# A convolution scratch laid out by channel group: windows of 96 positions, inputs loaded in halves

### What is the reference?

```python
h = rms_norm(x, norm_g) * (1 + scale) + shift          # scale, shift, gate from c
a, a_glu, a_gate, u, v, b_gate = split(h @ w_in)       # six parts of 1024 columns
# group A
a = a * sigmoid(a_glu)
a = depthwise_conv(a, conv_w, width=31, centred) + conv_b
y_a = silu(layer_norm(a, ln_g, ln_b)) * silu(a_gate)
# group B, in chunks of 128 positions, 8 heads
y_b = u * (w_s @ layer_norm(v) + b_s) * silu(b_gate)
x = x + gate * (concat(y_a, y_b) @ w_out)
return rms_norm(x, final_g)
```

### Which lines change?

A window yields 96 results instead of 98, so there are 43 windows instead of 42. `C_d` becomes [chunk, position in window, window x channel], so a partition's part of a stored chunk is one run of 43 x 128 elements; before, it was 42 separate pieces of 128. A `Ct` load becomes two transfers, whose pieces are 128 elements (before: one transfer with rows of 1024). A chunk's `Gw` load becomes two transfers, of 21 and 22 windows; for the chunks from 2 on, the first is issued where the whole load was, after the 4th group of the chunk before, and the second after its 8th group. The buffers behind `Gw` move by 512 bytes.

```diff
-WIN = 98
-TLEAD = 97
+WIN = 96
+TLEAD = 95
...
-    C_d = nc.dram_tensor("conv_scratch", [WIN * NW, D], BF16)
+    C_d = nc.dram_tensor("conv_scratch", [NB, WIN, NW * CCH], BF16)
...
-            def load_Gw(ch):
-                if ch == 0:
+            def load_Gw(ch, part):
+                if ch == 0 and part == 0:
...
-                if ch >= 2:
+                if ch >= 2 and part == 0:
                     sp.wait_ge(st_C[ch % 2], 16 * (ch // 2))
-                sp.dma_start(out=Gw[:, ch % 2, :, :],
-                             in_=bass.AP(G_d, ch * CCH, [[D, 128], [WIN * D, NW], [1, CCH]])
+                w0, w1 = ((0, NW // 2), (NW // 2, NW))[part]
+                sp.dma_start(out=Gw[:, ch % 2, w0:w1, :],
+                             in_=bass.AP(G_d, w0 * WIN * D + ch * CCH, [[D, 128], [WIN * D, w1 - w0], [1, CCH]])
                              ).then_inc(ld_Gw[ch % 2], 16)
...
             def store_C(ch):
                 sp.wait_ge(s_cev, GPC * (ch + 1))
-                sp.dma_start(out=bass.AP(C_d, (NW - 1) * WIN * D + ch * CCH, [[D, WIN], [-WIN * D, NW], [1, CCH]]),
-                             in_=Gw[0:WIN, ch % 2, :, :]).then_inc(st_C[ch % 2], 16)
+                sp.dma_start(out=C_d.ap()[ch], in_=Gw[0:WIN, ch % 2, :, :].rearrange("p w c -> p (w c)")
+                             ).then_inc(st_C[ch % 2], 16)
...
-                r0 = NW * WIN - (t + 1) * 128
-                sp.dma_start(out=Ct[:, t % 4, :], in_=C_d.ap()[r0:r0 + 128, :]).then_inc(ld_C[t % 4], 16)
+                p0 = 0
+                while p0 < 128:
+                    w, pos = divmod(t * 128 + 127 - p0, WIN)
+                    np_ = min(pos + 1, 128 - p0)
+                    sp.dma_start(out=Ct[p0:p0 + np_, t % 4, :].rearrange("p (h c) -> p h c", c=CCH),
+                                 in_=bass.AP(C_d, (WIN - 1 - pos) * NW * CCH + w * CCH,
+                                             [[NW * CCH, np_], [WIN * NW * CCH, NB], [1, CCH]])
+                                 ).then_inc(ld_C[t % 4], 16)
+                    p0 += np_
...
-                    if k % GPC == GPU - 1 and 1 <= ch < NB - 1:
-                        load_Gw(ch + 1)
+                    if k % GPC in (GPU - 1, 2 * GPU - 1) and 1 <= ch < NB - 1:
+                        load_Gw(ch + 1, k % GPC // GPU)
...
                     if k % GPC == 0:
-                        ac.wait_ge(ld_Gw[ch % 2], 16 * (ch // 2 + 1))
+                        ac.wait_ge(ld_Gw[ch % 2], 32 * (ch // 2 + 1))
```

More of the change, by code:

```diff
@@ L191, in build_program @@
         fgmat = put("fgmat", [128, D], F32)
+        at[0] = max(at[0], FG0 + 2 * NGP * CG * NW)
         cb = put("cb", [128, D], F32)
@@ L236, in build_program @@
         Gw = put("Gw", [128, 2, NW, CCH], BF16, OV + 24576)
+        GE = OV + 24576 + 4 * NW * CCH
         Gp = put("Gp", [128, NGP, CG, NW], BF16, FG0)
[L238 to L242, removed]
+        vhat = put("vhat", [128, 4, D], BF16, GE)
+        ub = put("ub", [128, 8, TB], BF16, GE + 8192)
+        tt = put("tt", [128, 2, TB], BF16, GE + 16384)
+        sgb = put("sgb", [128, 2, TB], BF16, GE + 18432)
+        wstg = put("wstg", [128, 2, D], F32, GE + 20480)
         Ct = put("Ct", [128, 4, D], BF16, OV)
@@ L246, in build_program @@
         sact = put("sact", [128, 2, 8, 256], BF16, OV + 16384)
-        sga = [put("sga0", [128, 8, TB], BF16, OV + 24576), put("sga1", [128, 8, TB], BF16, OV + 35328)]
+        sga = [put("sga0", [128, 8, TB], BF16, OV + 24576), put("sga1", [128, 8, TB], BF16, OV + 24576 + 2 * NW * CCH)]
         xres = put("xres", [128, 4, D], F32, WB0)
@@ L250, in build_program @@
         junk3 = put("junk3", [128, D], BF16, WB0 + 40960)
-        assert OV + 74752 <= nc.sbuf_usable_end
+        assert max(OV + 74752, GE + 28672) <= nc.sbuf_usable_end
         V_NORM_G, V_CLN_G, V_CLN_B, V_SLN_G, V_SLN_B, V_BSHIFT, V_BSCALE = range(7)
@@ L497, in sync_prog @@
                     load_T((n - 60) // 2)
-            load_Gw(0)
+            load_Gw(0, 0)
+            load_Gw(0, 1)
             load_T(2)
             load_hT(1)
-            load_Gw(1)
+            load_Gw(1, 0)
+            load_Gw(1, 1)
             def conv_dmas(slot):
@@ L1024, in c_stats @@
                 sl = t % 2
-                ve.wait_ge(ld_C[t % 4], 16 * (t // 4 + 1))
+                ve.wait_ge(ld_C[t % 4], 32 * (t // 4 + 1))
                 for u in range(2):
```

### What does the profiler show before the change?

How to read it: one execution, slowest core, us unless ns; L and a number is a source line. 1 busy time by engine, 2 the same in 40 slices (tenths; PEclk the granted TensorE clock), 3 DMA queues, 4 the chain that set the end, 5 groups by cost and what they waited for, 6 DMA issues and landing times.

```text
span 1045.5 us, 17730 instructions; the slowest of 8 cores (1036.6 to 1045.5 us)
## 1 busy us (share of the span) xinstructions
PE 972.5 (93%) x5821; PEld 481.7 (46%) x5928; DVE 552.1 (53%) x1046; ACT 409.7 (39%) x707; POOL 119.7 (11%) x189
## 2 busy tenths in 40 slices
PE   0589999999999989899999999989999999999996
PEld 0334444444445545455555554444444444444442
DVE  4653345444337747466666756653643735437243
ACT  1152444444335526263535442245244252442411
POOL 1010011112100101010100000010211212112011
PEclk9999999999999989999999999989999999999998
DMA  8996789998878879889989654353446344463241
GB/s 264 315 265 181 223 201 211 226 226 195 190 194 252 202 216 223 250 257 218 263 201 275 183 165 108 120 180 143 161 165 220 139 162 164 172 229 122 101 161 80
DMA packets 132416, 204.49 MB, mean 196 GB/s; under 512 B 82230, under 2 KB 90422, under 8 KB 125160
## 3 DMA queue, kind: packets, MB, share of 16 engines
q1 hardware_dynamic: 123368, 178.19, 56.7%
q0 software_dynamic: 8960, 25.17, 10.5%
HBM read 160.99 MB, written 50.74 MB: 203 GB/s over the span
## 4 chain that ended last, share of the span: by engine, by line
PE 83%; DMA 8%; DVE 2%; SPq 2%; issue 2%; ACT 1%; POOL 0%; DVEq 0%; POOLq 0%; ACTq 0%
PE ps L686 27%; PE ps L733 21%; PE ps L665 20%; PE ps L775 9%; DMA sb_T<-taps_scratch 3%; PE ps L678 2%; DMA sb_ada<-w_ada 2%; DMA sb_ada<-w_in 2%; SPq L415 2%; PE ps L713 1%; PE ps L651 1%; PE ps L695 1%; DMA conv_scratch<-sb_Gw 1%; ACT sb_junk L815 0%; DVE sb_cst L1027 0%
## 5 line engine op out<-in xcount | busy, mean ns | idle before, releaser
L665 PE MATMUL ps<-sb_wa,sb_hT 128*128 128x512 bf16 x999 | 225.6, 383 | 7.9 <-DVE sb_wa L946 4.1
L686 PE MATMUL ps<-sb_hT,sb_wb 128*128 128x512 bf16 x992 | 228.9, 383 | 1.7
L665 PEld LDWEIGHTS ps<-sb_wa,sb_hT 128*128 128x128 bf16 x1024 | 100.2, 99 | 127.6 <-issue 13.5
L686 PEld LDWEIGHTS ps<-sb_hT,sb_wb 128*128 128x128 bf16 x1024 | 98.3, 99 | 108.9 <-issue 4.7
L733 PE MATMUL ps<-sb_wout,sb_ybt 128*128 128x512 bf16 x510 | 120.7, 379 | 0.1
L733 PE MATMUL ps<-sb_wout,sb_sga 128*128 128x512 bf16 x490 | 118.7, 379 | 1.2
L686 PE MATMUL ps<-sb_hT,sb_wg 128*128 128x512 bf16 x503 | 113.3, 384 | 0.6 <-issue 0.2
L775 PE MATMUL ps<-sb_wb,sb_hT 128*128 128x512 bf16 x495 | 112.2, 379 | 1.0
L989 DVE SCALAR_TENSOR_TENSOR sb_Gt<-sb_th,ps 128x512 bf16<-128x512 bf16 x64 | 43.9, 686 | 107.2 <-ACT sb_th L833 107.2
L909 ACT ACTIVATE sb_sgb<-ps 128x512 bf16<-128x512 f32 x64 | 38.2, 596 | 147.9 <-PE ps L686 147.9
L843 ACT ACTIVATE sb_Gp<-sb_Gw 128x336 bf16<-128x336 bf16 x128 | 94.2, 776 | 2.8 <-DMA sb_Gw<-glu_scratch 2.8
(11 more groups left out here) (70 smaller groups left out, 871.0 us busy)
## 6 DMA issues: line engine op xcount, KB each, us to landing
sb_T<-taps_scratch SPq DMA_DIRECT2D x32, 1024.0 KB, 11.0
sb_xt<-x SPq DMA_DIRECT2D x32, 512.0 KB, 9.2
sb_hT<-hT_scratch SPq DMA_DIRECT2D x16, 1024.0 KB, 8.6
sb_xres<-x SPq DMA_DIRECT2D x32, 512.0 KB, 3.5
out<-sb_xres POOLq DMA_DIRECT2D x32, 512.0 KB, 3.0
sb_Gw<-glu_scratch SPq DMA_DIRECT2D x8, 1344.0 KB, 14.1
conv_scratch<-sb_Gw SPq DMA_DIRECT2D x8, 1029.0 KB
sb_ada<-w_ada SPq DMA_DIRECT2D x16, 512.0 KB, 8.5
```

Of the source, the lines that this page charges most:

```text
L665: mm = pe.matmul(ps[:, bs[s], :], lhsT=hT[:, (t // 4) % 2, j, (t % 4) * 128:(t % 4) * 128 + 128], rhs=wa[:, s, j, 512 * u:512 * u + 512], ...
L686: mm = pe.matmul(ps[:, b, :], lhsT=w[:, j, c * 128:(c + 1) * 128], rhs=hT[:, n % 2, j, :], start=(j == 0), stop=(j == KD - 1))
```

### How long did it take before?

| what | number |
|---|---|
| time, median of 3 runs | 1045.98 us (1045.19 to 1068.79) |
| profiled execution, its own time | 1047.08 us |
| its span, slowest core (of 1036.6 to 1045.5) | 1045.5 us |
| TensorE busy | 972.5 us, 93% |
| VectorE / ScalarE busy | 552.1 us / 409.7 us |
| DMA packets under 512 B, of all | 82230 of 132416 |
| `Gw` load: KB of the 8, us from issue to landing | 1344.0 KB, 14.1 (median) |
| `Ct` load: KB of the 32, us from issue to landing | 256.0 KB, 8.2 (median) |

### Faster or slower?

New time over old: 1.0035, so close to no change.

The kernel after the change takes 1048.77 us (median of 7 runs, 1047.67 to 1050.0) against 1045.98 us before: ratio 1.0035, 95% interval 1.002 to 1.0049. It is slower by 0.35%, some 3.7 us. The ratio compares the fast runs of each kernel alone, and the median of those before is 1045.1 us.

The account below looks back on a forecast made before the run. In the middle stage, TensorE's tap waits (about 9 us) and the lower clock beside them (4 us) set a ceiling near 13 us. Sum: 1046 - 12 + 4 = 1038 us, range 1029 to 1050.

Parts of the forecast that it names:

- The tap waits: Middle stage: TensorE waits 9.1 us in four waits for the tap matrices; most of the 9 us expected to go.
- gain of 12 us: Middle stage: expected from most of the 9 us of tap waits and some of the clock's 4 us.
- The 4 us: Second half of inputs, four groups later: some 10 us left in the dense v part, ScalarE may wait; 4 us lost.
- strongest way to end slower: Second half of inputs lands late in two or three chunks, about 5 us each, tap waits stay: about 1056 us.
- The store: Store of a chunk, 12.72 us in 256-byte pieces, ahead of late tap loads: about half with one run per partition.
- The clock: Two middle-stage stretches with tap waits, granted clock 0.95 and 0.94: costs about 4 us, some of it expected back.
- small pieces: Last stage: its loads take over the small pieces, where DMA engines have room and results are fetched well ahead.
- The 43rd window: Extra window: makes the copies and evictions about 1/42 longer, off the path.

### Why was the prediction wrong?

**The main cause.** The loss comes from the second half of the input load, which goes out four groups later than the whole load did. With the late half alone, on the old layout, the kernel took 1.0057 times the time of before (1.0038 to 1.0075). With the new windows and layout alone, both halves going out together, it took 0.9982 times that time (0.9969 to 0.9996). The product of the two, 1.0039, is close to the whole change (1.0035, 1.002 to 1.0049). Four more groups of delay gave 1.0424. In the trace of the slowest core the price is TensorE's wait for the copies of the inputs: 11.1 us after the change, 1.6 us before.

**The tap waits.** The prediction held that most of TensorE's 9.1 us of waits for the tap matrices would go. They went entirely, on all eight cores. The reason is the split: with it alone on the old layout the tap waits were gone on seven of eight cores and 0.5 us on the eighth, with the layout alone 3.1 to 8.3 us stayed. The tap load that took 24.25 us to land before took 15.1 us after the change, and it landed 4.5 us before TensorE would have needed it.

**The step that failed.** The prediction expected a gain of 12 us from the tap waits and the clock, put 4 us against it for the second half coming late, and so forecast 1038 us. The 4 us were the term that failed. TensorE's wait for the copies of the inputs was 11.1 us instead of 1.6, so the term was 9.5 us of waiting before any clock, and it ate the 9.1 us of tap waits that went. The reasoning was right in kind: after the eighth group little time is left. It had put that time at some 10 us, and ScalarE was in fact ready for the chunk 7.4 and 5.4 us after the issue in the first two chunks concerned. Two things were missed. The first is how long half a load takes: these two took 13.5 and 17.0 us to land, no less than the 14.1 us that was the median of the whole loads before, so 10 us would not have been enough either. The second is SyncE's own queue. In these two chunks the second half went out 10.6 and 10.9 us after the first, and in between SyncE was occupied with issuing, 8.70 us for two loads of the output weights and 7.33 us for one tap load. Those issues stood ahead of the second half only because it had been moved behind them. This part is read from the trace; no run took those issues away.

The prediction's strongest way to end slower, the second half late in two or three chunks at about 5 us each while the tap waits stay (1056 us), was half right: three chunks came late, at 0.3, 6.0 and 3.2 us, but the tap waits went. That the measured time still lies in the stated range of 1029 to 1050 us is no merit of the sum: a gain and a loss of like size cancelled.

**The store.** The prediction expected the store of a chunk to take about half of its 12.72 us once each partition's part is one run; no row of the trace stood behind the half. The same store took 12.28 us in the whole change, 11.92 us with the layout alone, and 11.96 us in the old layout with only the split, so the layout bought nothing there. What it did buy is the DMA engines' time. From 474 to 560 us their share was 0.90 at 239 GB/s before, 0.81 at 242 GB/s with the layout alone, and 0.88 at 242 GB/s with the split alone. The Trainium skill, "DMA: Bandwidth & Descriptors", section Specifications, says that transfers reach line rate only from 512 B up. The trace agrees in the share, not in the time of this store: it lands among other transfers, and the DMA engines moved 255 and 246 GB/s in the two 6 us stretches after its issue (344 to 356 us) against 241 and 201 GB/s before.

The layout also freed SyncE. Its next issue behind this store took 6.43 us before and 6.80 us with the split alone, but 0.43 us after the change and 0.33 us with the layout alone, and so SyncE came sooner to its wait for the store: it waited for stores 28.8 us after the change and 31.0 us with the layout alone, against 8.6 us before and 7.6 us with the split alone. That the transfers issued sooner behind the store took what it set free is the likely reading; no run isolated it.

**The clock.** The prediction counted on getting back some of the 4 us that the lower granted clock cost, reckoned as the missing share of the clock times TensorE's busy time. The clock rose in the stretch from 344 to 387 us (0.95 to 1.00) and fell in the two that follow (0.94 to 0.92, 0.99 to 0.96), where the new waits are. Reckoned in the same way over the three stretches (344 to 474 us), it cost 4.6 us before and 4.5 us after: nothing came back.

**The size of the loss.** The metric is the slowest core, and the waits differ by core. Adding TensorE's waits for taps and for input copies, and taking the core with the most:

| kernel | most on one core | against before | time against before, by ratio |
|---|---|---|---|
| before | 10.7 us | | |
| layout alone | 9.9 us | -0.8 us | -1.9 us |
| the whole change | 13.2 us | +2.5 us | +3.7 us |
| late half alone | 14.5 us | +3.8 us | +6.0 us |
| half later still | 40.6 us | +29.9 us | +44.5 us |

For the three that lose, a microsecond of wait costs about 1.5 us of time. The table is a loose measure, since in all kernels but the first the core with the most wait was not the slowest of its profile. But the same price comes out core by core. Over the 40 cores of the five kernels' profiles (8 each) the last convolution matmul starts 1.5 us later for each microsecond of these waits (a straight line fitted; correlation 0.996, and 0.95 without the last kernel). The lower clock is the likely part of the price beyond the wait itself: in the last kernel it was 0.88 over 130 us of the middle stage.

The mean of these waits over the eight cores hardly moved, 8.2 us before and 8.6 us after. After the change four cores waited 5.2 to 5.6 us, less than any core before (5.8 to 10.7 us), and four waited 10.0 to 13.2 us. The metric follows the latter. On the slowest core the last convolution matmul came 3.2 us later than before. Of these, 1.3 us were there at the first store of a chunk (342.79 and 344.07 us), ahead of any late half; the cores of one execution differ by more than that there (341.9 to 344.7 us before).

**What held.** The last stage paid little for its small pieces: from the last convolution matmul to the end the slowest core took 407.6 us before and 407.4 us after. The median of the eight cores rose by some 0.8 us. The 43rd window cost little: the copies into the convolution's operand went from 776 to 791 ns, off the path.

### What carries over to other kernels?

When a load is split so that others can pass, the part that is put off needs its own deadline: count from where the in-order issuing engine will really get to it (here it was held 7 to 9 us by its issues of other transfers), add the longest landing seen (17 us here, not the median), and compare with the consumer, which may run a step ahead. A lighter transfer is not a shorter one: look for what is issued behind it before counting its gain. And where several cores run, sum the waits on each, since the slowest sets the time.

### What did the runs show of the hardware that was not expected?

Issuing a transfer can hold SyncE for a good part of the time that the transfer takes. The issue of one tap load took 7.33 us of the 15.1 us until that load had landed, where others in the same kernel took 0.32 us. Two weight loads took 8.70 us to issue, where another pair took 0.86 us. The Trainium skill, "DMA: Bandwidth & Descriptors", section "Issuing engines are not separate DMA queues", calls the issue time usually small relative to the transfer; here it was not.

In the profiled execution after the change, one core of each pair ended about 8 to 10 us behind the other:

```profile
core 0: 1038.2 us, clock 0.988
core 1: 1047.2 us, clock 0.985
core 2: 1045.7 us, clock 0.987
core 3: 1037.5 us, clock 0.988
core 4: 1046.7 us, clock 0.988
core 5: 1038.7 us, clock 0.990
core 6: 1048.5 us, clock 0.985
core 7: 1038.3 us, clock 0.990
```

The four late cores waited 10.0 to 13.2 us for the input copies, the four others 5.2 to 5.6 us. The Trainium skill, "HBM Reference", section "Specifications (TRN2)", says that the two cores of a pair share their memory's bandwidth, which would fit a late core getting its loads later still. No run here took one core of a pair away, so this stays open. In the other executions after the change most pairs end some 5 us or more apart, but not all: cores 4 and 5 of one ended at 1045.7 and 1044.8 us.
